# Scores of the next attention unit ahead of this unit's projection tile, exponentials left behind the copy of the probabilities

## Chip, cores and metric

One core of a Trainium2 chip runs the whole program. The metric is the device time of one execution in microseconds. The kernel before took 647.09 us, the median of three runs (645.94 to 647.5).

## What is computed

One layer of a hybrid decoder, for 512 tokens of width 1024, all in float32 (dense projections as three matmuls of split operands):

```
xn = rms_norm(x, norm1_g);  u = xn @ w_in
y_lru  = RG-LRU(u[lru_x], gelu gate u[lru_g])                       # 512 wide
y_diff = rms_norm(diff_attention(rms_norm(q), rms_norm(k), v, lam)) # 4 heads, causal, 2 softmaxes each
y_mem  = memory_attention(rms_norm(mq), rms_norm(mk), mv)           # 4 heads, 256 memory rows
x = x + concat(y_lru, y_diff, y_mem) @ w_out
x = x + hierarchical_moe(rms_norm(x, norm2_g))                      # 32 experts, top 1 group, top 2 in it
```

In differential attention a query block of 128 rows sees the keys of its own and the earlier blocks: p = softmax(s1) - lam * softmax(s2), then p @ v.

## The kernel before

A function `order_of_work` (line 65) writes one list, `plan`, of short keys. Each engine's program walks the same list in the same order and issues what it has to do for each key, so the list is the order within every engine's queue; semaphores join the engines. SyncE loads weights by its own list.

The attention part consists of 24 units, in the order of the list `units`. The eight memory units m0 to m7 are (query block, pair of heads); the sixteen differential units d0 to d15 are (query block b, head), so d0 to d3 have b = 0 and 128 key columns, d4 to d7 256, d8 to d11 384, and d12 to d15 512. The loop over `units` puts these keys into the plan for a unit u:

- `dc`: VectorE's difference of the two exponentials (`difference`, L1459 to L1462), which ends in `p_ready`.
- the first tile of `fill[n]` (`project`, L1039): for m0 to m6 a tile of k or q (24 matmuls of 512 columns), for m7 none, for d0 to d3 a tile of v, from d4 on a tile of the output projection (4 matmuls in two passes, 8 rows), which VectorE adds to x (L1436).
- the pending transposes of earlier scaled rows (`turn`, L989), which ScalarE turns into features (L779). VectorE scales the rows before (L1408).
- `mt`/`dt`: TensorE's transposes of the probabilities (L989), and ScalarE's copy of them out of PSUM (`probs`, L787).
- `ms`/`ds` of unit u + 1: TensorE's scores (`mem_scores` L1059, `diff_scores` L1084), and VectorE's maxima (`mem_max` L1441, `diff_max` L1451 to L1453).
- `me`/`de` of unit u + 1: ScalarE's exponentials (L832, L844). They wait for the maxima.
- the rest of `fill[n]`: a second output tile, transposes of x2, router logits (`lo`, L1109), routing, row squares (L853).
- `mv`/`dv`: TensorE's products with the values (`mem_values` L1073, `diff_values` L1095). They wait for the copy.

The scores go to two PSUM banks (`ps`) in turn. A memory unit uses one, a differential unit both, and a bank is free for the use after next when the exponentials have read it (`ps_freed`). The transposes have two banks of their own (`pt`), freed by the copy or the feature copy; the tiles two (`pa`), freed by the addition, the copy or the scaling.

Behind attention come the last output tiles, routing, and 16 pairs of experts. SyncE asks for the first experts' gate and up weights when the last value product is done (`first_weights`, L531 and L535).

The part of the list that the change edits:

```
            plan.append((kind + 't', u))
            if n + 1 < len(units):
                k, v = units[n + 1]
                plan += [(k + 's', v), (k + 'e', v)]
            plan += f[1:]
            plan.append((kind + 'v', u))
```

Of the kernel before, what the change touches and what calls it, by code (L numbers as in the profile page):

```python
# [55 lines left out]
def build(nc, a, out):  # L56
# [8 lines left out]
    def order_of_work():  # L65

        plan = [('rs', 0), ('rs', 1), ('rt', 0), ('rs', 2), ('rt', 1), ('rs', 3), ('split_x', 0), ('rt', 2), ('split_x', 1),
                ('rt', 3), ('split_x', 2), ('split_w', 0), ('split_x', 3), ('split_w', 1),
                ('tile', 'lx', 0), ('split_w', 2), ('par', 0), ('rs', TB), ('tile', 'lx', 1), ('split_w', 3), ('conv', 0),
                ('rs', TB + 1), ('rt', TB), ('tile', 'lx', 2), ('split_w', 4), ('conv', 1), ('split_x', TB),
                ('rt', TB + 1), ('tile', 'lx', 3), ('split_w', 5), ('conv', 2), ('split_x', TB + 1),
                ('tile', 'lg', 0), ('split_w', 6), ('conv', 3), ('tile', 'lg', 1), ('split_w', 7), ('tile', 'lg', 2)]
        plan += [('split_c', 'mk', q) for q in range(QUARTERS)]
        plan.append(('tile', 'lg', 3))  # L80
        pending = []
        dense = ('mk', 'mq', 'mv', 'k', 'q', 'v')

        def last_tile(name, i):

            if name == 'mv' and i == MB - 1:
                plan.extend([('split_c', 'k', 0), ('lru_b', 2), ('split_c', 'k', 1), ('split_c', 'k', 2),
                             ('split_c', 'k', 3), ('lru_b', 3)])
            elif name in dense[:-2] and i == (MB if name in ('mk', 'mv') else TB) - 1:
                plan.extend(('split_c', dense[dense.index(name) + 1], q) for q in range(QUARTERS))  # L90

        def tile(name, i):
            last_tile(name, i)
            plan.append(('tile', name, i))
            while pending:
                plan.append(('turn', *pending.pop()))
            if name in per_head:
                plan.append(('scale', name, i))
                pending.append((name, i))

        early = [('mk', 0), ('mk', 1), ('mq', 0), ('mq', 1), ('mq', 2), ('mq', 3), ('mv', 0), ('mv', 1)]
        for n, k in enumerate(early):
            if n < NF:
                plan += [('gate', 'ga', n), ('gate', 'gx', n)]
            if n == NF:
                plan.append(('lru_a',))
            if n == NF + 2:
                plan += [('lru_b', 0), ('lru_b', 1)]
            tile(*k)

        two = lambda c, b: [('tile', f'wo{c}', (b, h)) for h in range(2)]
        fill = [[('tile', name, b)] for name in ('k', 'q', 'v') for b in tb]
        q_last = fill.pop(2 * TB - 1)[0]
        fill.insert(7, [])
        wo = lambda c, b, h: ('tile', f'wo{c}', (b, h))
        fill += [two(0, 0), two(0, 1), two(2, 0), two(1, 0) + [('xs', 0)],
                 [wo(0, 2, 0), ('x2', 0)], [wo(0, 2, 1), wo(2, 1, 0), ('lo', 0), ('route', 0)],
                 [wo(2, 1, 1), wo(1, 1, 0), ('weigh', 0)], [wo(1, 1, 1), wo(0, 3, 0), ('xs', 1)],
                 [wo(0, 3, 1), ('x2', 1)], [wo(2, 2, 0), ('lo', 1), ('route', 1)],
                 [wo(2, 2, 1), wo(1, 2, 0), ('weigh', 1)], [wo(1, 2, 1), ('xs', 2)]]  # L120
        units = [('m', u) for u in range(len(mem_units))] + [('d', u) for u in range(len(diff_units))]
        plan += [('ms', 0), ('me', 0), ('lru_y',)]
        for n, (kind, u) in enumerate(units):
            f = fill[n]
            if kind == 'd':
                plan.append(('dc', u))
            if f:
                last_tile(*f[0][1:])
            plan += f[0:1]
            plan.extend(('turn', *k) for k in pending)  # L130
            pending.clear()
            if kind == 'd' and u % NF == 0 and u > 0:
                plan.append(('scale', 'yd', u // NF - 1))
                pending.append(('yd', u // NF - 1))
            plan.append((kind + 't', u))
            if n + 1 < len(units):
                k, v = units[n + 1]
                plan += [(k + 's', v), (k + 'e', v)]
            plan += f[1:]
            plan.append((kind + 'v', u))  # L140
            if f and f[0][1] in per_head:
                plan.append(('scale', *f[0][1:]))
                pending.append(f[0][1:])
            if kind == 'm' and u % 2 == 1:
                plan.append(('scale', 'ym', u // 2))
                pending.append(('ym', u // 2))
            if (kind, u) == ('m', len(mem_units) - 1):
                plan += [('split_c', 'v', q) for q in range(QUARTERS)]
                tile(*q_last[1:])
        plan += [wo(2, 3, 0), ('x2', 2), ('scale', 'yd', TB - 1), ('turn', 'yd', TB - 1), wo(2, 3, 1), ('lo', 2)]  # L150
        plan += [('route', 2), ('weigh', 2)] + two(1, 3) + [('xs', 3), ('x2', 3), ('lo', 3), ('route', 3), ('weigh', 3)]
        return plan

    plan = order_of_work()
    lru_tiles = [('lx', f) for f in range(NF)] + [('lg', f) for f in range(NF)]
    dense = ('mk', 'mq', 'mv', 'k', 'q', 'v')
# [1626 lines left out]
```

## Time and profile before

| what | value |
|---|---|
| median of three runs | 647.09 us |
| the profiled execution's own time | 646.89 us |
| its span | 644.9 us |
| TensorE (PE) busy | 556.4 us, 86% |
| VectorE (DVE) busy | 283.0 us, 44% |
| ScalarE (ACT) busy | 167.7 us, 26% |
| GpSimd (POOL) busy | 104.4 us, 16% |

Times are microseconds from the start of the span. A row of the timeline gives the start, the time, engine, line, operation, output and input, shapes and count, and in square brackets the idle time of the engine just before and what ended it. Matmuls are pipelined: the time in a row of TensorE includes the way of the last result through the array, so the next matmul starts before the row's end, and what a group takes of the path is the distance from its start to the next start.

### The profile page before, as it was taken

To read this page: it belongs to the slowest core of one execution; us is meant where nothing else is said; L and a number is where in the kernel's file an instruction comes from. 1 tells how busy PE (TensorE), PEld (TensorE's weight loads), DVE (VectorE), ACT (ScalarE), POOL (GpSimd) and SP (SyncE) were. 2 spreads that over 40 slices of the span, in tenths; PEclk is the share of its full clock that TensorE was granted. 3 is DMA by queue.
4 is the path that set the end of the run, shared out by engine and by line. 5 is a ranking of instruction groups with operands and counts; after the bars stand their busy time and mean duration, and the time that the engine had idled before them with its cause. 6 is when DMAs were issued, how large, how long until landed. Compare 5 with 4: busy or idle time off the path is not lost.

```text
span 644.9 us, 7079 instructions
## 1 busy us (share of the span) xinstructions
PE 556.4 (86%) x2527; PEld 331.4 (51%) x2527; DVE 283.0 (44%) x670; ACT 167.7 (26%) x329; POOL 104.4 (16%) x151
## 2 busy tenths in 40 slices
PE   3499999899999999999988769999999787777773
PEld 2378777677787754454544563444443333333321
DVE  4658652882525444477674742223222222211232
ACT  5243556653536222321421200011100000000010
POOL 2710032112121000000101020311131111110005
PEclk9999999899999999999999958999999999999987
DMA  8863240330300544000006996999999999999964
GB/s 311 302 270 131 84 170 9 131 130 1 131 2 24 237 146 180 2 11 22 0 34 229 380 416 220 413 414 413 413 412 414 412 410 415 409 412 415 387 267 172
DMA packets 44007, 150.78 MB, mean 234 GB/s; under 512 B 7205, under 2 KB 7368, under 8 KB 39870
## 3 DMA queue, kind: packets, MB, share of 16 engines
q1 hardware_dynamic: 38222, 137.70, 54.8%
q0 software_dynamic: 4592, 8.36, 3.4%
q10 hardware_dynamic: 1152, 4.19, 1.6%
q8 instruction: 23, 0.38, 0.2%
q14 instruction: 18, 0.15, 0.1%
HBM read 142.15 MB, written 16.25 MB: 246 GB/s over the span
## 4 chain that ended last, share of the span: by engine, by line
PE 19%; SPq 17%; DMA 6%; issue 4%; DVE 3%; POOL 1%; ACT 1%; POOLq 0%; ACTq 0%; DVEq 0%
SPq L531 13%; PE pa L1227 8%; SPq L535 4%; PE po L1254 3%; PE pa L1039 3%; DMA act_t<-in_w_expert_down 1%; DMA y_scratch<-gates_w,idx 1%; PE pt L1213 1%; DMA work<-xn_scratch,idx 1%; DMA ring<-y_scratch 1%; DMA xn_scratch<-act_t 1%; POOL x_sb L727 1%; PE ps L1203 1%; PE pt L989 1%; PE ps L1109 1%
## 5 line engine op out<-in xcount | busy, mean ns | idle before, releaser
L1227 PE MATMUL pa<-upper,work 128*64 128x512 f32 x176 | 81.4, 611 | 17.2 <-DMA ring<-in_w_expert_up 9.1
L1039 PE MATMUL pa<-ring,upper 128*128 128x512 f32 x192 | 87.1, 597 | 0.0
L1227 PE MATMUL pa<-ring,work 128*64 128x512 f32 x256 | 81.4, 606 | 5.8 <-DMA ring<-in_w_expert_up 5.8
L1039 PE MATMUL pa<-ring_r 128*128 128x512 f32 x160 | 62.8, 392 | 0.0
L1680 DVE SCALAR_TENSOR_TENSOR memq<-memq,gw,pa 128x256 f32<-128x256 f32 x16 | 7.7, 480 | 124.2 <-ACT memq L937 124.2
L1227 PEld LDWEIGHTS pa<-upper,work 128*64 128x64 f32 x176 | 23.8, 141 | 71.7 <-issue 56.3
L1039 PEld LDWEIGHTS pa<-ring,upper 128*128 128x128 f32 x192 | 34.7, 190 | 39.1 <-issue 39.1
L1039 PE MATMUL pa<-x_sb_r,ring_r 128*128 128x512 f32 x128 | 53.2, 416 | 0.1
L1039 PE MATMUL pa<-x_sb_r,act_t_r 128*128 128x512 f32 x128 | 50.3, 393 | 0.0
L1039 PE MATMUL pa<-ring_r,memq_r 128*128 128x512 f32 x128 | 41.8, 403 | 7.7 <-DVE act_t_r L1576 7.7
L1254 PE MATMUL po<-upper,memq 128*64 128x512 f32 x88 | 41.7, 618 | 5.3 <-DMA act_t<-in_w_expert_down 2.9
L1254 PE MATMUL po<-ring,memq 128*64 128x512 f32 x128 | 41.8, 613 | 2.1 <-DMA ring<-in_w_expert_down 2.1
L937 ACT ACTIVATE memq<-pa 128x256 f32<-128x256 f32 x16 | 6.1, 384 | 143.5 <-PE pa L1227 143.5
L683 POOL TENSOR_TENSOR carrier<-half_neg 1x1 f32<-1x1 f32 x31 | 9.6, 310 | 195.1 <-ACT gates_w L953 178.9
L1227 PEld LDWEIGHTS pa<-ring,work 128*64 128x64 f32 x256 | 24.8, 139 | 29.4 <-issue 24.8
L989 PE MATMUL pt<-ident,upper 128*128 128x128 f32 x120 | 22.4, 319 | 19.5 <-DVE upper L1311 8.8
L1227 PE MATMUL pa<-act_t,work 128*64 128x512 f32 x80 | 35.9, 595 | 0.0
L1039 PEld LDWEIGHTS pa<-ring_r 128*128 128x128 f32 x160 | 30.4, 190 | 6.7 <-issue 1.0
L1690 DVE COPY gates_w<-po 128x512 f32<-128x512 f32 x15 | 10.4, 692 | 52.6 <-PE po L1254 52.6
L1039 PEld LDWEIGHTS pa<-ring_r,memq_r 128*128 128x128 f32 x128 | 25.0, 195 | 13.3 <-issue 8.0
L989 PEld LDWEIGHTS pt<-ident,upper 128*128 128x128 f32 x120 | 16.4, 169 | 29.2 <-issue 14.5
L1414 DVE TENSOR_REDUCE st<-work 128x4 f32<-128x512 f32 (+1 forms) x18 | 12.3, 684 | 39.6 <-ACT work L766 39.5
(233 smaller groups left out, 955.9 us busy)
## 6 DMA issues: line engine op xcount, KB each, us to landing
ring<-in_w_expert_down SPq DMA_DIRECT2D x16, 1024.0 KB, 17.9
ring<-in_w_expert_gate SPq DMA_DIRECT2D x32, 512.0 KB, 15.0
ring<-in_w_expert_up SPq DMA_DIRECT2D x32, 512.0 KB, 17.5
ring<-in_w_in SPq DMA_DIRECT2D x6, 2048.0 KB, 8.3
upper<-in_w_expert_gate SPq DMA_DIRECT2D x22, 512.0 KB, 13.9
upper<-in_w_expert_up SPq DMA_DIRECT2D x22, 512.0 KB, 15.2
upper<-in_w_expert_down SPq DMA_DIRECT2D x11, 1024.0 KB, 14.4
ring<-in_w_out SPq DMA_DIRECT2D x3, 2048.0 KB, 9.0
```

The lines of the kernel that those rows point to most:

```text
L531: sync.dma_start(slots[e % SLOTS][:, m * w + o:m * w + o + w // 2], v[e][:, o:o + w // 2]).then_inc(gate_up_in[e // 2 % RING][h], 16)
L535: sync.dma_start(slots[e % SLOTS][:, 2 * w:3 * w], wd_v[e]).then_inc(down_in[e // 2 % RING], 16)
L683: pool.tensor_tensor(carrier[0:1, i:i + 1], half_neg[0:1, 0:1], half_neg[0:1, 0:1], ALU.mult).then_inc(carried[i], 1)
L727: ins = pool.tensor_tensor(x_sb[:, b, :], x_sb[:, b, :], res[:, b, c, :], ALU.add)
L989: last = pe.transpose(dst[0:src.shape[1], o:o + src.shape[0]], src, ident[0:src.shape[0], 0:src.shape[0]])
L1039: last = pe.matmul(dst[:, :], x, y, start=(i == 0), stop=(i == len(pairs) - 1))
L1109: last = pe.matmul(dst[:, 0:NR], x2_t[b % 2][:, i, :], wr[:, i, :], start=(i == 0), stop=(i == KT - 1))
L1227: last = pe.matmul(pa[u][half, :].rearrange("p (w f) -> p w f", w=2), x_t[:, u, k, half], expert_gu(2 * p + s)[:, :, k, :], start=(k == 0) ...
L1254: last = pe.matmul(po[h][half, :], h_t[:, u, i, half], expert_d(2 * p + s)[:, i, h * 512:(h + 1) * 512], start=(i == 0), stop=(i == 1))
L1414: dve.tensor_reduce(st[:, 0, n, 0:g], sq[:, n % 2, :].rearrange("p (g d) -> p g d", g=g), AX, ALU.add).then_inc(ss_ready, 1)
L1680: dve.scalar_tensor_tensor(h_sb, silu, gw[:, p % LISTS, :], pa[p % 2][:, FE:2 * FE], ALU.mult, ALU.mult).then_inc(h_ready, 1)
L1690: dve.tensor_copy(y_sb[:, 512:1024], po[1][:, :]).then_inc(y_copied1, 1)
```

## The change

The scores and maxima of unit u + 1 are put ahead of unit u's first tile, behind its difference; the exponentials stay behind the copy of unit u's probabilities.

```diff
@@ -124,6 +124,9 @@
             f = fill[n]
             if kind == 'd':
                 plan.append(('dc', u))
+            if n + 1 < len(units):
+                k, v = units[n + 1]
+                plan.append((k + 's', v))
             if f:
                 last_tile(*f[0][1:])
             plan += f[0:1]
@@ -135,7 +138,7 @@
             plan.append((kind + 't', u))
             if n + 1 < len(units):
                 k, v = units[n + 1]
-                plan += [(k + 's', v), (k + 'e', v)]
+                plan.append((k + 'e', v))
             plan += f[1:]
             plan.append((kind + 'v', u))
             if f and f[0][1] in per_head:
```

All lines below the edit have numbers higher by 3 in the changed kernel, so L1084 is L1087 there.

TensorE's queue from the end of m1's tile of k to the start of the next tile, before (pt is the transposes' bank, ps the scores', po the values', pa the tiles'):

```order
L1039 MATMUL pa<-x_sb_r,act_t_r 128x512
L989 MATMUL pt<-ident,work 128x128 x4
L989 MATMUL pt<-ident,upper 128x128 x4
L1059 MATMUL ps<-memq 128x256 x2
L1073 MATMUL po<-memq,work 128x128 x4
L1039 MATMUL pa<-x_sb_r,ring_r 128x512
```

The same place with the change:

```order
L1042 MATMUL pa<-x_sb_r,act_t_r 128x512
L992 MATMUL pt<-ident,work 128x128 x4
L992 MATMUL pt<-ident,upper 128x128 x4
L1076 MATMUL po<-memq,work 128x128 x4
L1062 MATMUL ps<-memq 128x256 x2
L1042 MATMUL pa<-x_sb_r,ring_r 128x512
```

Nothing stands between the transposes of the probabilities and the values now. The row of scores behind the values is that of m3, one unit further on; m2's scores went ahead of the tile whose end the first row shows.

TensorE's queue from the values of d12 to the values of d13, before:

```order
L1095 MATMUL po<-upper,work 128x128 x4
L1039 MATMUL pa<-ring,upper 128x512 x4
L989 MATMUL pt<-ident,work 128x128 x4
L989 MATMUL pt<-ident,upper 128x128 x4
L1084 MATMUL ps<-upper 128x512 x2
L1109 MATMUL ps<-wr,act_t 128x40 x8
L1095 MATMUL po<-upper,work 128x128 x4
```

With the change:

```order
L1098 MATMUL po<-upper,work 128x128 x4
L1087 MATMUL ps<-upper 128x512 x2
L1042 MATMUL pa<-ring,upper 128x512 x4
L992 MATMUL pt<-ident,work 128x128 x4
L992 MATMUL pt<-ident,upper 128x128 x4
L1112 MATMUL ps<-wr,act_t 128x40 x8
L1098 MATMUL po<-upper,work 128x128 x4
```

The scores of d14 stand ahead of the output tile, and the router logits follow the transposes directly.

VectorE's queue at d14, from the end of routing (memq) on, before: the difference, the addition of the tile, then the maxima of d15.

```order
L1514 TENSOR_TENSOR memq<-memq 128x32
L1459 RECIPROCAL rr<-rs 128x2
L1460 TENSOR_SCALAR rr<-rr,lam_s 128x1
L1461 TENSOR_SCALAR upper<-upper,rr 128x512
L1462 SCALAR_TENSOR_TENSOR upper<-upper,rr 128x512
L1436 TENSOR_TENSOR x_sb<-pa,x_sb 128x512
L1451 TENSOR_TENSOR ps<-ps,cmask 128x128
L1452 TENSOR_REDUCE mx<-ps 128x1
L1453 TENSOR_SCALAR nb<-mx 128x1
L1451 TENSOR_TENSOR ps<-ps,cmask 128x128
L1452 TENSOR_REDUCE mx<-ps 128x1
```

With the change:

```order
L1517 TENSOR_TENSOR memq<-memq 128x32
L1462 RECIPROCAL rr<-rs 128x2
L1463 TENSOR_SCALAR rr<-rr,lam_s 128x1
L1464 TENSOR_SCALAR upper<-upper,rr 128x512
L1465 SCALAR_TENSOR_TENSOR upper<-upper,rr 128x512
L1454 TENSOR_TENSOR ps<-ps,cmask 128x128
L1455 TENSOR_REDUCE mx<-ps 128x1
L1456 TENSOR_SCALAR nb<-mx 128x1
L1454 TENSOR_TENSOR ps<-ps,cmask 128x128
L1455 TENSOR_REDUCE mx<-ps 128x1
L1456 TENSOR_SCALAR nb<-mx 128x1
L1439 TENSOR_TENSOR x_sb<-pa,x_sb 128x512 x2
```

The maxima stand between the difference and the addition of the tile, and that addition and the next one follow each other.

## Rows read from the trace of the kernel before

**Rows 1.** Busy time by stretch: us, engines, granted clock, DMA share, GB/s.
```profile
core 0: us, PE busy (x) PEld busy (x) DVE busy (x) ACT busy (x) POOL busy (x), PEclk, DMA share, GB/s
116.00:134.00 18.00, 15.72 (x66) 12.51 (x65) 14.98 (x17) 11.73 (x16) 2.40 (x4) 0.91 0.34 117
143.00:200.00 57.00, 53.43 (x292) 43.98 (x290) 21.11 (x37) 23.77 (x55) 12.14 (x13) 1.00 0.10 38
...
290.00:345.00 55.00, 49.88 (x190) 25.57 (x189) 37.98 (x123) 15.59 (x37) 2.71 (x6) 1.00 0.05 19
```
**Rows 2.** TensorE's waits from 134 to 345 us: total, times, longest.
```profile
PE pt L989 <- DVE upper L1462: 4.2, 5, 1.3
...
PE pt L989 <- DVE work L1408: 0.6, 1, 0.6
```
**Rows 3.** Waits of SyncE's queue: total, times, longest.
```profile
SPq L531 <- PE po L1095: 107.5, 1, 107.5
```
**Rows 4.** Timeline of m2: start, us, engine, line, operation.
```profile
159.10 1.03 PE L1059 MATMUL ps<-memq 128*128 128x256 f32 x4
159.31 0.60 ACT L787 ACTIVATE work<-pt 128x512 f32<-128x512 f32 x1 [0.32 <-PE pt L989]
...
159.97 1.14 PE L1073 MATMUL po<-memq,work 128*128 128x128 f32 x8
```
**Rows 5.** Timeline, m0's transposes.
```profile
140.77 0.66 PE L989 MATMUL pt<-ident,upper 128*128 128x128 f32 x4 [1.53 <-ACT upper L832]
```
**Rows 6.** Timeline of d1.
```profile
220.62 0.49 PE L1084 MATMUL ps<-upper 64*128 64x128 f32 x4
221.11 0.27 ACT L787 ACTIVATE work<-pt 128x128 f32<-128x128 f32 x1
...
221.43 0.49 PE L1095 MATMUL po<-upper,work 128*128 128x128 f32 x2 [0.32 <-ACT work L787]
...
221.99 0.37 ACT L844 ACTIVATE upper<-ps,nb 128x128 f32<-128x128 f32 x1 [0.61 <-DVE nb L1453]
...
222.25 0.20 ACT L844 ACTIVATION_READ_ACCUMULATOR upper<-ps,nb 128x1 f32 x1
```
**Rows 7.** Timeline of d8.
```profile
275.57 0.55 PE L989 MATMUL pt<-ident,upper 128*128 128x128 f32 x3 [1.34 <-DVE upper L1462]
...
276.05 0.92 PE L1084 MATMUL ps<-upper 64*128 64x384 f32 x4
276.21 0.49 ACT L787 ACTIVATE work<-pt 128x384 f32<-128x384 f32 x1 [2.84 <-PE pt L989]
276.90 1.16 PE L989 MATMUL pt<-ident,x_sb 128*128 128x128 f32 x8
```
**Rows 8.** Timeline, the transposes of d4, d10 and d14.
```profile
239.91 0.44 PE L989 MATMUL pt<-ident,upper 128*128 128x128 f32 x2 [0.89 <-DVE upper L1462]
...
294.18 0.55 PE L989 MATMUL pt<-ident,upper 128*128 128x128 f32 x3 [0.89 <-DVE upper L1462]
...
331.42 0.66 PE L989 MATMUL pt<-ident,upper 128*128 128x128 f32 x4 [0.87 <-DVE upper L1462]
```
**Rows 9.** Timeline of d13: copy, exponential of d14, logits.
```profile
321.17 0.59 ACT L787 ACTIVATE work<-pt 128x512 f32<-128x512 f32 x1
...
323.27 0.69 ACT L844 ACTIVATE upper<-ps,nb 128x512 f32<-128x512 f32 x1 [1.51 <-DVE nb L1453]
...
324.20 1.06 PE L1109 MATMUL ps<-wr,act_t 128*128 128x40 f32 x8 [2.20 <-ACT upper L844]
```
**Rows 10.** Timeline of TensorE after the wait at 119 us.
```profile
119.02 1.12 PE L989 MATMUL pt<-ident,work 128*128 128x128 f32 x4 [2.17 <-DVE work L1408]
...
120.81 0.63 PE L1039 MATMUL pa<-ring_r 128*128 128x512 f32 x1
121.23 0.63 PE L1039 MATMUL pa<-x_sb_r,act_t_r 128*128 128x512 f32 x1
```
**Rows 11.** Timeline, the values of m3.
```profile
169.33 1.16 PE L1073 MATMUL po<-memq,work 128*128 128x128 f32 x8 [1.02 <-ACT work L787]
```
**Rows 12.** Timeline, the values of d15.
```profile
342.62 1.16 PE L1095 MATMUL po<-upper,work 128*128 128x128 f32 x8 [0.82 <-ACT work L787]
```

## The prediction

> **What bounds the kernel now.** I read the views from coarse to fine. First the stretches: while attention runs, TensorE is busy for 53.4 of 57 us and 49.9 of 55 us and every other engine for 38 us or less, at a granted clock of 1.00, with the transfers nearly idle [rows 1]. So from 143 to 345 us TensorE's own queue is the path, and a change of order there costs or gives what it does to TensorE's idle time. Second, TensorE's waits between 134 and 345 us [rows 2]: 4.2 us in five places before the transposes of the probabilities, for VectorE's difference (L1462), and 0.6 us for a scaled row block (L1408). Third, SyncE's queue: the expert weights are not asked for until the last value product, a wait of 107.5 us (L531 behind PE L1095) [rows 3], so what attention loses or gains is handed on to the transfer-bound expert stage. Last, the timeline of single units, for what stands in front of what.
>
> I call the units m0 to m7 (memory attention) and d0 to d15 (differential), and a step by the unit whose transposes it holds. A unit's *scores* are its matmuls into ps, its *copy* is ScalarE's L787, its *values* are the matmuls into po.
>
> **What moves.** No instruction is added or removed on any engine. On TensorE 23 score groups move from between transposes and values to ahead of the projection tile; on VectorE the maxima move with them; ScalarE, GpSimd and SyncE keep their order. What counts is what the scores covered where they stood, and what covers them where they now stand.
>
> **Loss 1: m1 to m6.** In m2 TensorE issues the next unit's scores at 159.10 and the values at 159.97, 0.87 us later. The copy runs from 159.31 to 159.91 [rows 4]. The copy hangs on the transposes, and these on the projection tile, its square and the feature copy; the scores don't enter. So with the scores gone the values still can't begin before about 159.96: the 0.87 us turn from work into a wait, and the same 0.87 us of scores are executed in front of the tile, where TensorE had no wait. Each step loses 0.87 us: 6 x 0.87 = **5.2 us**. I take off 0.1 for steps in which the copy had been done a little before the scores. Bounds: 0 if the copy came earlier, which nothing here would make it do, and 1.03, the row's full duration.
>
> m0 and m7 lose nothing. m0's transposes wait 1.53 us for exponentials behind a table load [rows 5]; m1's scores, moved ahead of that tile, fall into that wait. In m7 d0's scores, some 0.43 us, fall into the 0.6 us wait for L1408 [rows 2].
>
> **Loss 2: d0 to d3.** Scores of 128 columns show 0.49 us [rows 6]; the path sees 0.43, as the 0.92 of 384 columns is 0.85 start to start in [rows 7]; that is 0.21 for each further 128 columns. In d1 the copy ends at 221.38 and the values start at 221.43 [rows 6]: again the values stay where they are. But there is a second cost. A differential unit's two score matmuls use both ps banks, so those of the next unit need this one's two exponentials, which follow the copy on ScalarE. One takes 0.46 us to the end of its read-out (221.99 to 222.45) [rows 6], two in a row about 0.82. Starting as the copy ends, the second frees its bank some 0.78 us after the copy; the values are through 0.29 us after it. So the scores in their new place take 0.49 + 0.21 = 0.70 us instead of 0.43. d0: 0.43 (its predecessor's exponentials are long done). d1 and d2: 0.70 each. d3, whose step issues the first 256-column scores: 0.8. Together **2.6 us**. Bounds: 4 x 0.43 = 1.7 if the exponentials come in time, and 3.5 if each handover costs 0.2 more.
>
> **Gain: the steps with output-projection tiles.** From d4 on a second tile, or other TensorE work, stands between transposes and values, so the copy is covered without the scores, and the scores ahead of the first tile fill the wait for the difference.
> - d4: its transposes wait 0.89 us [rows 8]. Its scores there must also wait for d4's own exponentials, as above; they take the whole 1.0 us in front of the tile, the transposes start where they did, and the 0.63 us of scores behind them are gone: -0.65.
> - d8: a wait of 1.34, of which the 0.85 us of 384-column scores fill 0.85 [rows 7]. But then x2's transposes follow directly (276.90 before), and their second half needs the bank that the copy empties (276.21 + 0.49): about 0.3 back. -0.55.
> - d10: a wait of 0.89, filled by 0.85: -0.85 [rows 8].
> - d12: the rest of the 4.2 us is 0.2; filled; x2's transposes wait some 0.4 for the copy: +0.2.
> - d13: the router logits wait 2.20 us for the first exponential of d14 (323.27 to 324.20). Its maximum is now ready early, so it follows the copy (321.17 + 0.59) at about 321.7, and the logits start at 322.6 instead of 324.20: 1.6 saved, but the scores of 512 columns, 0.43 + 3 x 0.21 = 1.06 us, are now executed ahead: -0.55 [rows 9].
> - d14: a wait of 0.87 [rows 8], filled: -0.87.
> - d5 to d7, d9, d11, d15: nothing waits before or after; 0.
>
> Together **-3.3 us**. Ends: -4.2 - 1.6 = -5.8 if all of it came free, and -2 if the new waits at x2 and d4 are twice my size. VectorE's maxima now stand before the addition of a projected tile and push it back by about 2 us; the bank it frees is wanted two tiles later, so I cost that at nothing. If it weren't covered, each wo tile would show a wait for L1436.
>
> **Sum.** 5.1 + 2.6 - 3.3 = **+4.4 us**. Behind attention everything moves with it: the last value product starts the weight stream, and the last logits start the experts. The profiled execution took 646.89 us (span 644.9), 0.2 below the median of 647.09. So 646.9 + 4.4 = 651.3, and against the median 651.5; I say **651.4 us**.
>
> **Rivals.**
> 1. *TensorE's clock falls in the new waits.* After a wait of 2.17 us the matmuls at 120.81 and 121.23 start 0.42 us apart and last 0.63 us [rows 10], which is the lower level (1.2 GHz), and the stretch shows 0.91. In m3 the values wait 1.02 us for the copy behind 0.87 us of scores [rows 11]: with the scores gone TensorE stands still for 1.9 us there. For: the size is that of the wait before the fall. Against: the 2.20 us wait before the logits left the clock at 1.00 [rows 1, 9]. A clock of 0.91 over 18 us is 3.2 us at half speed, which costs 1.6 us of work: one such fall gives 651.4 + 1.6 = 653.0. The Trainium skill (TensorE: Matmul & The Clock Gate, "A second HAM failure mode: psum-queue depth-cycling") says that frequent short idles between groups of matmuls can make the clock gate oscillate. By that rule the ten new waits would all be at risk, not m3's alone, and the sum would be above 653 us. The trace disagrees so far: the stretch from 143 to 200 us has short waits in several steps and 1.00 throughout [rows 1].
> 2. *Faster: the copy isn't what gates the values.* If the values in m1 to m6 and d0 to d3 could start when the scores are gone, no time would be lost there and only the gains were left: 646.9 - 3.3 = 643.6. It decides from the point where less than 0.33 us instead of 0.77 us is lost in each of the ten steps. For: by the rows the values start within 0.06 us of the end of both copy and scores in m2, so that step alone can't tell. Against: in d1 TensorE had a wait of 0.32 us after the scores, put down to L787, and in m3 1.02 us [rows 6, 11]; at d15, where no scores stood between, the values waited 0.82 us for it [rows 12].
> 3. *Same: the loss is swallowed behind attention.* The expert stage is bound by transfers, so a late TensorE might find its weights waiting. But the stream itself starts with the last value product [rows 3], so it shifts too. Then 647.1.
>
> **How the numbers follow.** A measurement of this kernel can tell about 0.3% (1.9 us) from no change. The sum: 0.74, of which 0.04 lands within 0.3% (gains at their full end, losses at their low end). Clock: 0.12. Faster: 0.05. Swallowed: 0.09. So faster 0.05, same 0.13, slower 0.82. For the range I take the ends of the terms not all at once: 1.5 below the sum for larger gains, 1.5 above for handovers, then down to 648.3 towards the swallowed case and up to 654.8 for the clock.
>
> **What would show it.** Right: TensorE waits for L787 (L790 there) before the values in ten steps, 0.8 to 1 us longer than now in m1 to m6; new waits of about 0.3 us for the exponentials before the scores of d2 to d4; the waits for the difference gone but for some 0.5 us at d8; the last values and the first expert load about 4.4 us later. Wrong: m1 to m6 steps of unchanged length, or stretches between 143 and 240 us below 1.00 (rival 1), or the last value product late but the end not (rival 3).

## The result, and the profile after

The changed kernel takes **654.07 us** (median of 4 runs, 651.6 to 655.1) against 646.52 (4 runs, 643.75 to 647.5) for the kernel before, run beside it: a ratio of 1.011, interval 1.008 to 1.0145, so 5 to 9 us slower. The forecast was 651.4 in a range of 648.3 to 654.8. The same kernel, run once more on another chip, gave 653.08 against 646.67: 1.009, interval 1.005 to 1.012.

From the page of the profile of the changed kernel (655.1 us, of which the span is 653.1): the span, the busy time of the engines, and TensorE's granted clock in 40 slices.

```profile
span 653.1 us, 7079 instructions
...
PE 563.4 (86%) x2527; PEld 337.1 (52%) x2527; DVE 281.3 (43%) x670; ACT 163.9 (25%) x329; POOL 104.4 (16%) x151
...
PEclk9599999899999999999979957999999899999988
```

A slice is 16.3 us. The 21st digit, the 7, is the tail of attention (327 to 343 us); it and the 5 of the second slice were 9 in the profile of before.

The stretches that [rows 1] showed of before, cut where the change has one effect and then the other: busy time by engine, granted clock, DMA share, GB/s.

```profile
core 0: us, PE busy (x) PEld busy (x) DVE busy (x) ACT busy (x) POOL busy (x), PEclk, DMA share, GB/s
143.00:240.00 97.00, 85.17 (x440) 69.59 (x441) 39.31 (x90) 34.77 (x85) 14.69 (x16) 1.00 0.17 66
240.00:325.00 85.00, 83.46 (x302) 44.03 (x300) 50.42 (x148) 21.55 (x63) 5.12 (x10) 1.00 0.17 68
325.00:345.00 20.00, 18.36 (x64) 10.68 (x63) 12.56 (x43) 4.66 (x12) 0.00 (x0) 0.83 0.07 27
```

The same three stretches of the kernel before:

```profile
143.00:240.00 97.00, 90.83 (x465) 72.17 (x464) 41.09 (x97) 38.05 (x91) 15.18 (x17) 1.00 0.22 82
240.00:325.00 85.00, 80.29 (x296) 40.87 (x296) 53.91 (x153) 23.69 (x62) 3.92 (x9) 1.00 0.12 50
325.00:345.00 20.00, 18.25 (x75) 9.93 (x75) 12.59 (x48) 4.95 (x13) 0.75 (x2) 1.00 0.08 29
```

So TensorE idles 5.7 us longer in the first stretch, where a part of the loss also stands in score groups that last longer, and 3.2 us less in the second: the losses and the gains of the forecast, in their places. The 0.83 of the last stretch was not in the sum.

What TensorE waited for between 134 and 353 us (in total, times, longest), to be read against [rows 2]:

```profile
PE po L1076 <- ACT work L790: 7.6, 8, 1.9
PE po L1098 <- ACT work L790: 4.0, 5, 1.0
...
PE ps L1112 <- ACT upper L847: 1.6, 1, 1.6
...
PE pt L992 <- DVE upper L1465: 0.3, 1, 0.3
```

The wait for the difference, 4.2 us in five places before, is 0.3 us in one place. In its stead stand 11.6 us in 13 places before the values, all for ScalarE's copy (L790 now). The view of before had 3.4 us in 6 places for it:

```profile
PE po L1095 <- ACT work L787: 2.0, 4, 0.8
PE po L1073 <- ACT work L787: 1.4, 2, 1.0
```

m2, where [rows 4] had scores, copy and values side by side (start, us, engine, line, operation, and in brackets the idle time before it):

```profile
161.87 0.63 PE L992 MATMUL pt<-ident,upper 128*128 128x128 f32 x4 [0.53 <-ACT upper L782]
162.53 0.60 ACT L790 ACTIVATE work<-pt 128x512 f32<-128x512 f32 x1 [0.32 <-PE pt L992]
163.18 1.16 PE L1076 MATMUL po<-memq,work 128*128 128x128 f32 x8 [0.69 <-ACT work L790]
```

and m3's values, 1.02 us of wait in [rows 11]:

```profile
173.46 1.16 PE L1076 MATMUL po<-memq,work 128*128 128x128 f32 x8 [1.88 <-ACT work L790]
```

In m2 the values still start 0.05 us after the copy ends (163.13), with TensorE idle where the scores used to stand.

d1, as in [rows 6]:

```profile
228.37 0.28 PE L992 MATMUL pt<-ident,upper 128*128 128x128 f32 x1
...
229.06 0.27 ACT L790 ACTIVATE work<-pt 128x128 f32<-128x128 f32 x1
229.22 0.37 ACT L847 ACTIVATE upper<-ps,nb 128x128 f32<-128x128 f32 x1
229.39 0.49 PE L1098 MATMUL po<-upper,work 128*128 128x128 f32 x2 [0.74 <-ACT work L790]
...
229.56 0.38 ACT L847 ACTIVATE upper<-ps,nb 128x128 f32<-128x128 f32 x1
229.81 0.76 PE L1087 MATMUL ps<-upper 64*128 64x128 f32 x4
229.81 0.22 ACT L847 ACTIVATION_READ_ACCUMULATOR upper<-ps,nb 128x1 f32 x1
...
230.50 0.50 PE L1042 MATMUL pa<-memq_r,ring_r 128*128 128x512 f32 x1
```

Values to tile is 1.11 us here (229.39 to 230.50). Before it was 0.25 us. The score group, 0.49 us before, takes 0.76: its second half stands until the second exponential has been read out at 230.03.

And the end of attention, to be read against [rows 8, 9]:

```profile
329.33 0.60 PE L992 MATMUL pt<-ident,upper 128*128 128x128 f32 x4
...
331.56 2.73 PE L1112 MATMUL ps<-wr,act_t 128*128 128x40 f32 x16 [1.64 <-ACT upper L847]
...
334.09 2.06 PE L1098 MATMUL po<-upper,work 128*128 128x128 f32 x8
...
336.08 2.08 PE L1087 MATMUL ps<-upper 64*128 64x512 f32 x4
...
338.09 4.31 PE L1042 MATMUL pa<-ring,upper 128*128 128x512 f32 x8
```

The values take 2.06 us where d12's, of the same shape and number, took 1.06. The granted clock (the number behind POOL's in each row) says when it fell and for how long:

```profile
331.50:332.50 1.00, 0.94 (x9) 0.97 (x9) 0.00 (x0) 0.59 (x2) 0.00 (x0) 1.00 0.99 406
332.50:339.30 6.80, 6.80 (x24) 4.55 (x24) 4.44 (x23) 0.21 (x1) 0.00 (x0) 0.50 0.02 8
339.50:342.00 2.50, 2.50 (x7) 1.09 (x6) 2.11 (x7) 0.00 (x0) 0.00 (x0) 1.00 0.02 7
```

TensorE had run matmuls with no listed wait since 322.75, stood 1.64 us, and came out of the wait at the full level. Some 0.9 us later, within the logits, the clock fell to the lower level (1.2 GHz). It stayed there for 6.8 us, and was back within the 4.31 us tile.

**Where the time went.** The start of the values of each unit gives the length of each step. m1 to m6 are longer by 0.85, 0.89, 0.92, 0.85, 0.85 and 0.91 us (5.27 together), m7 shorter by 0.20; d0 to d3 longer by 0.63, 0.79, 0.89 and 1.12 (3.43); d4, d8, d10 and d11 shorter by 0.62, 0.60, 1.03 and 0.30; d9 and d12 longer by 0.19 and 0.14; d5 to d7 are equal. Against the first profile of before, d13 and d14 are *longer* by 0.37 and 1.40. The table gives the two parts of the path for every kernel that was profiled: from m0's values to d12's (where every profile has a clock of 1.00), and from d12's to d15's. The last column is how long the granted clock was 0.50 at or behind d13's logits.

| profile | m0 to d12, us | d12 to d15, us | half clock, us |
|---|---|---|---|
| before, as shown ahead of the prediction | 173.36 | 27.05 | none |
| before, profiled twice more | 173.37, 173.33 | 29.14, 29.25 | 6.8, 6.8 |
| changed kernel, twice | 179.63, 179.50 | 28.81, 28.82 | 6.8, 6.8 |
| e1_mem | 178.42 | 27.62 | 3.4 |
| e2_from_d5 | 171.81 | 27.21 | 3.4 |
| e3_not_d13 | 179.62 | 29.17 | 6.8 |
| e4_turns_after | 174.78 | 27.19 | 3.4 |
| e5_turns_from_d5 | 169.46 | 28.82 | 6.8 |
| e6_d0_d3 | 175.67 | 29.29 | 6.8 |
| e7_logits_later | 171.79 | 26.09 | none there |
| e8_turns_logits | 169.48 | 26.08 | none there |

The first column repeats to within 0.13 us for the same order of work and is what I lean on. The second moves by 2.2 us for one and the same kernel, and follows the third: only profiles with the same length of half clock can be compared in it.

### The profile page after: what moved, and what is told of

Same layout as the page of the kernel before. It is cut to its first block, busy times and chain, and to the rows that moved or that the text cites. A ratio compares the mean times of both kernels' runs of the same rounds, so it can differ in the third digit from the quotient of the medians.

```text
span 653.1 us, 7079 instructions
## 1 busy us (share of the span) xinstructions
PE 563.4 (86%) x2527; PEld 337.1 (52%) x2527; DVE 281.3 (43%) x670; ACT 163.9 (25%) x329; POOL 104.4 (16%) x151
## 4 chain that ended last, share of the span: by engine, by line
PE 37%; SPq 17%; DMA 6%; issue 5%; ACT 2%; DVE 2%; POOL 1%; POOLq 0%; ACTq 0%; DVEq 0%
PE pa L1042 17%; SPq L534 13%; PE pa L1230 8%; SPq L538 3%; PE po L1257 3%; PE ps L1087 2%; PE pt L992 2%; PE po L1098 2%; DMA act_t<-in_w_expert_down 1%; PE pt L1216 1%; DMA y_scratch<-gates_w,idx 1%; DMA ring<-y_scratch 1%; DMA work<-xn_scratch,idx 1%; DMA xn_scratch<-act_t 1%; POOL x_sb L730 1%
## 5 line engine op out<-in xcount | busy, mean ns | idle before, releaser
L1230 PE MATMUL pa<-upper,work 128*64 128x512 f32 x176 | 83.1, 622 | 15.4 <-DMA ring<-in_w_expert_up 7.6
L1230 PE MATMUL pa<-ring,work 128*64 128x512 f32 x256 | 83.1, 613 | 5.8 <-DMA ring<-in_w_expert_up 5.8
L1439 DVE TENSOR_TENSOR x_sb<-pa,x_sb 128x512 f32<-128x512 f32 x24 | 16.6, 691 | 33.8 <-PE pa L1042 33.7
```

Of the source, the lines that this page charges most:

```text
L1230: last = pe.matmul(pa[u][half, :].rearrange("p (w f) -> p w f", w=2), x_t[:, u, k, half], expert_gu(2 * p + s)[:, :, k, :], start=(k == 0) ...
L1439: dve.tensor_tensor(x_sb[:, b, o], pa[PA[k] % 2][:, :], x_sb[:, b, o], ALU.add).then_inc(wo_added, 1)
```

## The experiments

All edits are in `order_of_work`. n counts the units, m0 is 0, d0 is 8.

**The changed kernel again.** The first question was whether the clock's fall at d13 is part of the change: it wasn't in the trace of before, and in the changed kernel it was.

> The changed kernel once more. In its first profile attention lost 8.0 us between the values of m0 and of d15, of which I put 3.3 us down to a fall of TensorE's clock at the logits of d13 (331.6 to 339 us), 4.7 us to the order itself. Theory A (order plus a clock fall that the order brings): the fall is there again at the same place, the time is again 7 to 8 us above before. Rival B (the fall is chance, as the start of the program showed one too): no fall at d13 in this profile, and 4 to 5 us above before.

Measured: 653.08 us (4 runs), 6.4 above before on that chip, fall at d13 again, the steps as in the first profile.

**One part alone: early scores in the memory units only.**

```
-            if n + 1 < len(units):
+            if n + 1 < len(units) and n < 8:
                 k, v = units[n + 1]
                 plan.append((k + 's', v))
...
             plan.append((kind + 't', u))
             if n + 1 < len(units):
                 k, v = units[n + 1]
+                if not (n < 8):
+                    plan.append((k + 's', v))
                 plan.append((k + 'e', v))
```

> Only the steps m0 to m7 have the early scores, d0 to d15 are as before. Theory A: the first loss alone, six steps of 0.85 to 0.9 us, less 0.2 at m7: 5.1 us above before (about 651.7), no clock fall at the logits of d13, since that step is as before. Rival C (the loss in m1 to m6 isn't the bare copy but what the early maxima do to VectorE's queue): the same number here, but waits of TensorE that name VectorE. Rival B: a fall of the clock at any place, as often as in the changed kernel.

Measured: m0 to d12 178.42, +5.05 us, which is loss 1 as worked out. Rival C fell: the waits of m0 to m7 name the copy (L792 here), and VectorE's part of the waits hasn't grown (3.3 us, against 4.2 for L1462 in [rows 2]; the missing 0.9 is d14's wait).

```profile
PE po L1078 <- ACT work L792: 7.6, 8, 1.9
PE pt L994 <- DVE upper L1467: 3.3, 4, 1.3
...
331.88 2.05 PE L1100 MATMUL po<-upper,work 128*128 128x128 f32 x8
```

The last row contradicts theory A: the clock fell behind the logits of d13, though that step is as before. The whole time was 650.25 us, a ratio of 1.005 (1.003 to 1.0065), so 2 to 4 us above before where 5.1 was expected. The other 1.5 us could stand in the second column of the table (27.62 with a short fall, where the two repeats of before had 29.2 with a long one), but one profile can't show it for six runs.

**The other end alone: early scores from d5's step on** (the same edit with `n >= 13`).

> Only the steps d5 to d14 have the early scores. Theory of the prediction, without a clock fall: -0.55 (d8) -0.85 (d10) +0.2 (d12) -0.55 (d13) -0.87 (d14) = 2.6 us below before (about 643.9). Theory A, with the clock fall that the bare wait before the logits of d13 brings (+3.3): 0.7 us above before, which is the same within the measurement, and half clock after the logits in the profile.

Measured: 643.96 us, ratio 0.9947 (0.993 to 0.9965); m0 to d12 -1.56, where 1.2 was forecast for d8, d10 and d12. The gains are real, and this kernel is faster than before. The half clock that theory A expected behind the logits was there (3.4 us of it), but not its time of 0.7 us above before: the kernel before, as it turned out, has the fall too.

**All but the move at d13** (the same edit with `n != 21`). If the logits' nearer exponential brought the fall, the old order at d13 should take it away.

> The changed kernel, but in step d13 the scores of d14 stay between the transposes and the logits. Theory A: the clock stays at 1.00 there; 3.3 us come back and the 0.55 us gained at d13 go: 2.7 us below the changed kernel (about 651.4). Rival B: the clock falls as often as with the changed order, and the time stays within 1 us of the changed kernel.

Measured: 653.35 us, and the fall was there, with the 2.20 us wait of before. So the new order at d13 isn't needed for it. This run shows one thing more. Its d14 has early scores and its d13 has not, and from d12 to d15 it takes 29.17 us, as long as the kernel before with the same length of half clock (29.14, 29.25). With the fall, the early scores at d14 gained nothing.

**The kernel before, profiled twice more,** nothing edited, because e3 left one reading: that the first profile of before was the exception.

> The kernel before, profiled again. All five profiles of changed kernels show half clock behind the logits of d13, also the two in which that step is as before; the one profile of before doesn't. If the fall belongs to the early scores: 1.00 there again, and 200.4 us from the values of m0 to those of d15. If it belongs to the wait of 2.2 us that the kernel before has too, and falls or not by chance: half clock there in this one, and 202 to 204 us.

> The same once more, to see whether executions of one program differ in this.

It was: both repeats have the fall, and 202.5 and 202.6 us from m0's values to d15's. The end of attention in the first of the two:

```profile
324.11 3.60 PE L1109 MATMUL ps<-wr,act_t 128*128 128x40 f32 x16 [2.20 <-ACT upper L844]
...
327.51 2.05 PE L1095 MATMUL po<-upper,work 128*128 128x128 f32 x8
329.36 4.29 PE L1039 MATMUL pa<-ring,upper 128*128 128x512 f32 x8
333.49 0.60 PE L989 MATMUL pt<-ident,upper 128*128 128x128 f32 x4
```

Same program and wait as in [rows 9], but the group of 16 takes 3.60 us and the values 2.05. In the stretch around it the granted clock is 0.90 (it was 1.00 in the first profile):

```profile
310.00:345.00 35.00, 31.72 (x122) 18.38 (x121) 24.01 (x73) 8.71 (x20) 1.95 (x4) 0.90 0.04 16
```

The fall doesn't need the change: of the eleven profiles with a wait of 1.64 or 2.20 us before these logits, ten have it, and only the first one of before hasn't. Whether the change makes it more frequent, three profiles of before can't tell.

The last row of the first fence matters for the prediction. These are d14's transposes, which waited 0.87 us for VectorE's difference in [rows 8]; here they don't wait, as the half-speed work ahead of them took longer than VectorE needed. So 6.8 us at half clock take 3.4 us from TensorE (an estimate from the granted clock), of which the kernel before gets back the wait of 0.87; it pays 2.1 us in all (29.14 against 27.05), so another 0.4 us is covered somewhere that I haven't traced.

**Is it the copy that holds the values?** If so, other work between the transposes of the probabilities and the values should give back what the scores gave. The changed kernel has the transposes of the projected tile (*turns*) in front; they can stand behind.

```
-            plan.extend(('turn', *k) for k in pending)
-            pending.clear()
+            if n >= 12:
+                plan.extend(('turn', *k) for k in pending)
+                pending.clear()
...
             plan.append((kind + 't', u))
+            plan.extend(('turn', *k) for k in pending if n < 12)
+            if n < 12:
+                pending.clear()
```

> The changed kernel, but for m0 to d3 the pending transposes of scaled rows come behind the transposes of the probabilities, so ScalarE's copy of the probabilities comes ahead of its feature copy. Nothing else moves. Theory A (the copy, late behind square and feature copy, gates the values): the values start 0.55 to 1.4 us earlier after each tile's end in m1 to m7 and d0, in all about 7 us below the changed kernel (about 646.5). Rival C (VectorE's early maxima or TensorE itself make the loss): no more than 1 us below it.

Measured: 4.85 us less from m0 to d12 than the changed kernel, where about 7 was expected; rival C, which allowed 1 us, is refuted. Six of the seven steps from m1 to m7, and d0, are shorter by 0.6 to 1.1 us; m7 is longer by 0.1 and d1 by 0.6. The time of 646.87 us against 646.43 for before (ratio 1.0015, 0.999 to 1.004) matches the expected 646.5, but partly by luck, as this profile's half clock was a short one (27.19 from d12 to d15). Its m2:

```profile
159.99 0.60 PE L996 MATMUL pt<-ident,upper 128*128 128x128 f32 x4
160.42 0.60 PE L996 MATMUL pt<-ident,work 128*128 128x128 f32 x4
160.73 0.59 ACT L794 ACTIVATE work<-pt 128x512 f32<-128x512 f32 x1
...
161.46 0.63 PE L996 MATMUL pt<-ident,work 128*128 128x128 f32 x4 [0.44 <-ACT work L794]
...
161.93 1.06 PE L1080 MATMUL po<-memq,work 128*128 128x128 f32 x8
```

Transposes of `work` at 160.42 run beside the copy, and the values follow the next group without a wait. The second group, which needs a bank that the copy empties, waits 0.44 us instead. TensorE's waits for the copy before the values fall from 11.6 to 6.5 us. The edit does two things at once: it puts work into the gap, and it lets the copy run ahead of ScalarE's feature copy. Their shares weren't separated. The Trainium skill (Perfetto Trace Analysis, Optimizing Tensor Performance, Matmuls) says that independent groups of matmuls should rotate through different PSUM banks, so that the evacuation of one overlaps the matmuls of the next. The trace agrees, with 2.35 to 4.85 us of path as its price here.

**The two together:** e2's scores and e4's turns.

> Scores early only in d5 to d14, and the pending transposes behind those of the probabilities in m0 to d3. The copy is still covered by the scores, and comes earlier: 0.2 us less in m1, m2, m5, m6 each, 0.5 in m3, m4 and d0, 0.1 in m7, 2.3 us together. With the 2.7 us of the early scores from d5 on: 5.0 us below before (about 641.7). If the copy doesn't gate the values: 2.7 below.

Measured: 641.70 us, ratio 0.992 (0.988 to 0.9955); m0 to d12 -3.9 against before, -2.35 against e2, which is the 2.3 that was expected. The median stands between two groups of five runs, 638.0 to 639.9 and 643.5 to 645.2 us; the profile is of the upper one (644.81).

**The remaining part alone: early scores in d0 to d3** (`8 <= n < 12`).

> Only the steps d0 to d3 have the early scores. Theory A: d0 to d3 lose 0.6, 0.8, 0.9 and 1.1 us as in the changed kernel's trace, 3.4 together, and the wait of 0.89 at d4 goes, because its exponentials are early: 2.5 us above before (about 649.0). TensorE waits for the copy 0.7 to 1.0 us in each of the four. By the prediction's own sizes it would be 2.6 - 0.9 = 1.7 above.

Measured: 649.41 us, ratio 1.004 (1.0015 to 1.007). m0 to d12 +2.30: d0 to d3 together +3.34, the step of d4 -1.11. So loss 2 is as large alone as within the change.

**The logits away from their wait.** With a further output tile in front of them, TensorE has work while the exponential is awaited. The edit also leaves the scores of d15 where they were before.

```
-                 [wo(0, 3, 1), ('x2', 1)], [wo(2, 2, 0), ('lo', 1), ('route', 1)],
-                 [wo(2, 2, 1), wo(1, 2, 0), ('weigh', 1)], [wo(1, 2, 1), ('xs', 2)]]
+                 [wo(0, 3, 1), ('x2', 1)], [wo(2, 2, 0), wo(2, 2, 1), ('lo', 1), ('route', 1)],
+                 [wo(1, 2, 0), ('weigh', 1)], [wo(1, 2, 1), ('xs', 2)]]
...
+            if n + 1 < len(units) and 13 <= n < 22:
```

> Scores early in d5 to d13, and the router logits of d13 behind one more output tile, so that they don't wait for the exponential of d14 (d14's first tile moves to d13). If the half clock after the logits comes from the bare wait of 1.6 to 2.2 us ahead of them: granted clock 1.00 from 310 to 345 us, the wait and the fall gone, about 2.5 us below the kernel with early scores from d5 on (641.5 against 643.96). If the clock falls for another reason: only about 0.8 us below it, and half clock near 325 us all the same.

and the same with the turns of e4:

> The same, and the pending transposes behind those of the probabilities in m0 to d3. With the 2.3 us of that and the 2.5 us of the logits: 639.2 us, below before by 7 us. If the two don't add: 641 or more.

Measured: 643.82 us (0.996, 0.993 to 0.999) and 641.46 (0.992, 0.989 to 0.995). In the second kernel's trace:

```profile
320.52 3.60 PE L1048 MATMUL pa<-ring,upper 128*128 128x512 f32 x8
323.95 1.87 PE L1118 MATMUL ps<-wr,act_t 128*128 128x40 f32 x16
...
331.10 0.65 PE L998 MATMUL pt<-ident,upper 128*128 128x128 f32 x4 [0.87 <-DVE upper L1471]
...
338.75 0.66 PE L998 MATMUL pt<-ident,upper 128*128 128x128 f32 x4 [1.42 <-DVE upper L1471]
```

The wait before the logits is gone and so is the fall (clock 1.00 from 310 to 345 us), but routing now ends later, and d14 and d15 wait 0.87 and 1.42 us for the difference. From d12 to d15 the profile shows 26.1 us, 2.7 less than in e5. The medians, 641.46 and 641.70, don't show it, nor do 643.82 and 643.96 for the pair without turns, and both expected times (639.2 and 641.5) were missed by 2.3 us. In e7 a later fall took some back (a tile of 5.27 us at 340.92). For e8 no cause was found; the medians are a weak comparison there, as e5's stands between its two groups and each pair was measured on different chips. That stays open. Version e5 or e8, about 0.8% below before, is the fastest found.

## Why the prediction was right in its direction, and where it was off

- **Loss 1 held** (5.2, less 0.1). m1 to m6 lost 5.27 us, m7 gained 0.20; alone it was 5.05. The values stayed with the copy, and the scores before them turned into a wait. m0 was unchanged: 9.48 us from its scores to its values in both kernels.
- **Loss 2 was 0.8 too small.** The mechanism, score banks that wait for two exponentials, is the one in d1's rows. The size was 3.43 instead of 2.6: 0.63, 0.79, 0.89 and 1.12 against 0.43, 0.70, 0.70 and 0.8. In d1 the tile starts 0.47 us after the second read-out (230.03 to 230.50), behind the score matmul that waited for it, and 1.11 us after the values, where 0.95 would follow from my terms (0.25 + 0.70). Each of the four steps cost 0.1 to 0.3 us more than its term. My upper bound of 3.5 held it.
- **The gains up to d12 held.** Forecast for d4, d8, d10 and d12 -1.85; measured -2.11, and -2.22 with d9 and d11, which I had at 0. d9 lost 0.19, since its moved scores wait for a bank as in loss 2 (1.10 us instead of 0.92); d10 and d11 gained 0.18 and 0.30 more than their terms. At d8 the transposes wait 0.30 us of the former 1.34, where I had said about 0.5. From m0 to d12 the forecast comes to 5.1 + 2.6 - 1.85 = 5.85, the trace to 6.27.
- **The step that failed is the gain at d14** (-0.87, of the -1.42 for d13 and d14 together). The waits of the changed kernel were as forecast: the logits wait 1.64 us (I had 1.6), and the wait of 0.87 at d14 is gone. But with half clock behind the logits that wait is gone in the kernel before too (both repeats), so there is nothing for the early scores to fill. Compared at the same length of half clock, the new order gains 0.3 to 0.5 us from d12 to d15: 28.8 against 29.14 to 29.29 with 6.8 us of it, 27.2 (e2, e4) against 27.62 (e1) with 3.4. That is about the d13 term (-0.55). e3, with the early scores at d14 alone, gains nothing. That d15's scores in d14's step now run at half clock (2.08 us instead of 1.13) only decides which matmuls are slow: both 6.8 and 3.4 us of half clock were seen with either order. So the d14 term was 0.87 too large, and the two together 1.0, because I had taken one execution's rows [rows 8, 9], in which the clock stayed up, for a property of the kernel. What the new order gives without a fall no profile shows.
- **The sum.** 6.27 - 0.4 = 5.9 us on the path, taken against the repeats of before, where 4.4 was forecast. 5.9 us is 0.9% of 646.5, inside the interval of both measurements of the changed kernel (1.008 to 1.0145, 1.005 to 1.012). The parts add up as well: 5.05 (e1), 2.81 (d0 to d4 in the changed kernel), -1.56 (e2) give 6.30. The medians differ by 7.5 and 6.4 us; what they have beyond 5.9 isn't found in the steps. That 654.07 lies in the range is partly luck: it is above 652.9, in the part that I had added for a clock fall brought by the change, and no such fall was shown.
- **Behind attention** the delay is handed on as said. SyncE's queue waits 107.1 us for the last values, against the 107.5 of [rows 3]:

```profile
SPq L534 <- PE po L1098: 107.1, 1, 107.1
```

  and from d15's values to the end of the span it is 301.0 us, against 302.3, 298.8 and 299.8 in the three profiles of before. **Rival 3** (swallowed) is refuted: the last values are later, and the end with them.
- **Rival 1** (a fall in the new waits, at m3) was wrong in its cause. m3's wait became 1.88 us as computed, and the clock stayed at 1.00 from 143 to 240 us, with ten lengthened waits in it. A fall did come, at another place, and two of three profiles of the kernel before have it too. The Trainium skill's page (TensorE: Matmul & The Clock Gate, "A second HAM failure mode: psum-queue depth-cycling") has frequent short idles make the clock oscillate; from 143 to 240 us they did not, and the measurement decides. The same page of the Trainium skill (What's actually happening) calls the stretch at the lower clock "run-variable" at a kernel's start: one and the same kernel counts different numbers of slow matmuls. The traces agree that it varies from run to run, but show it a little later: the clock is 1.00 from 0 to 16 us in all three profiles of the kernel before, and between 16 and 32 us 1.00, 0.57 and 0.57, the second of them by this row,

```profile
16.00:32.00 16.00, 7.87 (x26) 6.23 (x27) 9.66 (x9) 4.20 (x6) 11.77 (x17) 0.57 0.85 295
```

  and the same program differs from execution to execution in mid-kernel too.
- **Rival 2** (the copy isn't the gate) is refuted by m2 and d1 above, where the values start 0.05 and 0.06 us after the copy with nothing in front of them, and by e4, which brought the copy forward and filled the gap: 4.85 us came back.
- The small new waits for exponentials that I said the waits view would show at d2 to d4 aren't listed there. They lie inside the score groups, which start in time and last longer (0.76 us instead of 0.49). VectorE's delayed addition of the tile (L1439) cost nothing: TensorE waits for it nowhere in that view.

## What to carry to other kernels

Before moving work ahead of a step, look at what it covers where it stands: if the wait behind it ends with another engine's copy, moving the work turns it into idle time of the same length, one for one, until something else stands in the gap. The move pays only where a wait stands in front and other work remains behind, so decide it step by step (here it pays from d5 on) and put independent transposes into the gaps. And before an absolute row from one profile goes into a sum, profile the kernel again: behind a wait after which the clock stayed up once it may fall the next time, and a later wait that the sum wants to fill may then not be there.

## What the runs showed of the hardware that I had not expected

- TensorE's clock after the same wait in the same program: 1.00 in one profile of the kernel before, 1.2 GHz for 6.8 us in the other two. The fall doesn't begin at a fixed place: just before the wait ends in one repeat of before (323.9 us), 0.9 us after it in the changed kernel, some 2.5 us after it in e4; and it lasted 6.8 us in seven profiles and 3.4 in three. After a wait of 1.88 us before m3's values the clock never fell in the profiles of the changed kernel; after one of 1.64 us before the logits it did in both. I can't say what makes the difference. In e7 and e8, without the wait before the logits, no fall stood there.
- The spread of one program: the kernel before gave 643.0 to 650.0 us in 26 runs on one chip. The 12 with a mean clock of 0.962 or more averaged 645.2 us, the 14 of 0.956 or less 648.1. On the chip of e0 to e3 the two groups (4 and 6 runs) differed by only 0.4 us, so the mean clock doesn't explain all of it. The gap between the two groups is about half of what this change does, and the whole spread of 7 us is more, which is why the steps of the trace, equal to within 0.13 us, carry the argument here and the totals only confirm it. The first profile of before was a rare execution: its mean clock was 0.971, and of the 57 runs of the same kernel beside the experiments two reached that (0.972 and 0.973).
